# Output tiles multiplied between mixer parts, head statistics a part later in other banks, all residual adds on VectorE

## The edit

In layers 1 to 3 the 12 output tiles are multiplied at the end of parts 7, 8, 11, 12, 13, 15, 16, 17, 19, 20, 22 and 23, in layer 0 at the end of parts 12 to 23, all in banks 6 and 7. Their post-norm, add and pre-norm are put between the parts' work. The head statistics of part p are multiplied in part p + 2 instead of p + 1, and in banks 0 and 1, once these are copied; `ca` gets a third buffer, and the head norms come a part later. All adds are on VectorE, and all roots but those of the first six tiles on GpSimd. In the first layer eight tiles instead of six are transposed by TensorE, VectorE copies them, the parts begin with column tiles 0 and 1 for all four groups, and the loads of weights, vectors and tokens are ordered differently.

```diff
-BURST = 12
-TURNED = 6
+FIRST = 6
+TURNED = 8
...
-    first = [(0, 3), (1, 3), (0, 2), (1, 2), (2, 3), (2, 2), (0, 1), (1, 1), (2, 1), (3, 3), (3, 2), (3, 1),
-             (0, 0), (1, 0), (2, 0), (3, 0)]
-    return first + [(ci, j) for ci in (4, 5) for j in ZORDER]
+    return [(ci, j) for j in ZORDER for ci in (0, 1)] + [(ci, j) for ci in range(2, 6) for j in ZORDER]
...
+MIX_STEPS = [(12, 13, 14, 15, 16, 17, 18, 19, 20, 21, 22, 23)] + [(7, 8, 11, 12, 13, 15, 16, 17, 19, 20, 22, 23)] * 3
+NMIX = 12
+UP_STEPS = {1: 12, 2: 13, 3: 14, 4: 15, 5: 16}
+O_FREED = 6
+UP_POSTS = {0: (11,), 2: (12,), 3: (13,), 4: (14,), 5: (15,), 6: (16,)}
+UP_SQUARES = {0: (10,), 1: (11,), 2: (12,), 3: (13,), 4: (14,), 5: (15,), 6: (16,)}
+UP_NORMS = {0: (9, 10), 1: (11,), 2: (12,), 3: (13,), 4: (14,), 5: (15,), 6: (16,)}
+
+
+def out_tile(l, p):
+    return [(l, "o", t) for t, s in enumerate(MIX_STEPS[l]) if s == p]
+
+
+def out_squares(l, p):
+    return [(l, "o", t) for t in range(NMIX - 2) if MIX_STEPS[l][t + 2] == p]
+
+
+def out_norms(l, p):
+    return [(l, "o", t) for t in range(NMIX - 3) if MIX_STEPS[l][t + 3] == p]
...
+INIT_STEPS = {2: 6, 3: 7, 4: 8, 5: 9, 6: 10, 7: 11, 8: 12, 9: 13, 10: 14, 11: 15, 12: 16}
+
+
+def late_squares(l, p):
     if l == 0:
-        return [("i", 0, t) for t in INIT_IN.get(p, ())]
+        return [("i", 0, INIT_STEPS[p])] if p in INIT_STEPS else []
     return [(l - 1, "d", 15)] if p == 1 else []
 
 
-def ua_post(l, i):
-    return [(l, "o", BURST + i)] if BURST + i < NT else []
-
-
-def ua_late(l, i):
-    return [(l, "o", BURST + i - 1)] if BURST + i <= NT else []
+def late_norms(l, p):
+    return late_squares(l, p - 1) if p else []
...
-DB_PAIRS = (1, 2, 3, 0, 1, 2, 0, 1, 3)
+DB_PAIRS = (1, 2, 3, 1, 2, 0, 1, 2, 3)
+UP_PAIRS = (1, 3, 0, 2)
...
-USES = [("i", 0, t) for t in range(NT)] + POSTS
-USE_AT = {u: i for i, u in enumerate(USES)}
+USES = NORMS
+USE_AT = NORM_AT
...
-        ca = take(368, 2)
+        ca = take(368, 3)
...
-                own(6, A_LN, (l, p))
-                own(7, A_LN, (l, p))
+                own(0, A_LN, (l, p))
+                own(1, A_LN, (l, p))
                 pe.wait_ge(A_SQ, (l, p, 0))
-                pe.i.matmul(bank(6, 0, n), onesblk.ap(0, 128), sqc[p % 2].ap(0, n), start=True, stop=True)
+                pe.i.matmul(bank(0, 0, n), onesblk.ap(0, 128), sqc[p % 2].ap(0, n), start=True, stop=True)
                 pe.wait_ge(A_SQ, (l, p, 1))
-                pe.i.matmul(bank(7, 0, n), ones128.ap(0, 128), sqp[p % 2].ap(0, n),
+                pe.i.matmul(bank(1, 0, n), ones128.ap(0, 128), sqp[p % 2].ap(0, n),
...
-                            pe.wait_ge(D_FIN, (l, PART_AT[l][ci, j], 1))
+                            pe.wait_ge(D_FIN, (l, PART_AT[l][ci, j], 0))
...
+                    z_product(l, p, 0)
+                    z_product(l, p, 1)
+                    z_product(l, p, 2)
+                    if p >= 2:
+                        mean_squares(l, p - 2)
                     if p:
-                        mean_squares(l, p - 1)
+                        pool_mix(l, p - 1)
+                    z_product(l, p, 3)
                     if l == 0 and p == 0:
                         turn(("i", 0, 3), 2)
                         turn(("i", 0, 4), 3)
-                        turn(("i", 0, 5), 0)
-                out_product((l, "o", 0), 0)
+                        turn(("i", 0, 5), 2)
+                    for u in late_norms(l, p):
+                        if by_pe(u):
+                            turn(u, 3)
+                    for u in out_tile(l, p):
+                        out_product(u, 3)
+                mean_squares(l, NPART - 2)
                 pool_mix(l, NPART - 1)
-                out_product((l, "o", 1), 1)
-                mean_squares(l, NPART - 1)
-                out_product((l, "o", 2), 0)
-                out_product((l, "o", 3), 1)
-                k = 2
-                for t in range(4, BURST):
-                    out_product((l, "o", t), k)
-                    k = (k + 1) % 4
+                turn_of = 0
                 for i in range(NPAIR):
                     for t_ in range(2):
-                        ua_pair[l, i, t_] = k
+                        ua_pair[l, i, t_] = UP_PAIRS[turn_of % 4]
                         up_product_a(l, i, t_)
-                        k = (k + 1) % 4
-                    for u in ua_post(l, i):
-                        out_product(u, k)
-                        k = (k + 1) % 4
+                        turn_of += 1
...
-            for t in range(3):
+            for t in range(FIRST):
                 squares_pre(("i", 0, t))
-                if t:
-                    turned_copy(("i", 0, t - 1), t - 1)
-            turned_copy(("i", 0, 2), 2)
             act.wait_ge(VEC_IN, 0)
             act.wait_ge(D_INIT, 0)
             for l in range(L):
+                act.wait_ge(VEC_IN, min(l, 1))
                 for p in range(NPART):
+                    if p:
+                        for u in out_tile(l, p - 1):
+                            squares_post(u)
                     z_copies(l, p)
+                    if p >= 2:
+                        head_logs(l, p - 2)
+                    newest_tap(l, p)
+                    if p >= 2:
+                        head_roots(l, p - 2)
                     if p:
-                        head_squares(l, p - 1)
-                    newest_tap(l, p)
-                    for u in z_late(l, p):
+                        conv_squares(l, p - 1)
+                        pool_squares(l, p - 1)
+                    for u in late_squares(l, p) + out_squares(l, p):
                         squares_pre(u)
-                    if l == 0 and p == 0:
-                        turned_copy(("i", 0, 3), 2)
-                        turned_copy(("i", 0, 4), 3)
-                        turned_copy(("i", 0, 5), 0)
-                    if p:
-                        head_roots(l, p - 1)
-                squares_post((l, "o", 0))
-                head_squares(l, NPART - 1)
-                squares_post((l, "o", 1))
-                head_roots(l, NPART - 1)
-                squares_pre((l, "o", 0))
-                for t in range(2, BURST):
-                    squares_post((l, "o", t))
-                    squares_pre((l, "o", t - 1))
+                for u in out_tile(l, NPART - 1):
+                    squares_post(u)
+                head_logs(l, NPART - 2)
+                head_roots(l, NPART - 2)
+                conv_squares(l, NPART - 1)
+                pool_squares(l, NPART - 1)
...
-                if added(u)[0] is D_ADD:
-                    x = xv[slot_of(u)].ap(0, D, p)
-                    dve.wait_ge(X_IN[slot_of(u)], u)
-                    dve.wait_ge(D_POST, u)
-                    dve.i.tensor_tensor(x, x, tv, ALU.add).then_inc(D_ADD.h, D_ADD.up(u))
+                x = xv[slot_of(u)].ap(0, D, p)
+                dve.wait_ge(X_IN[slot_of(u)], u)
+                dve.wait_ge(D_POST, u)
+                dve.i.tensor_tensor(x, x, tv, ALU.add).then_inc(D_ADD.h, D_ADD.up(u))
+
+            def turned_copy(u, k):
+                a, p = tile_col(u[2])
+                dve.wait_ge(T_MM, u)
+                src = pair(k).rearrange("p (k c) -> p k c", k=KT)[:, :, 0:p]
+                dve.i.tensor_copy(h3[:, :, a:a + p], src).then_inc(D_HT.h, D_HT.up(u))
...
                     if p:
                         older_taps(l, p - 1)
+                    if p >= 3:
+                        head_norm(l, p - 3, 1)
+                    if p:
                         pooling(l, p - 1)
                         conv_gate(l, p - 1)
-                    if p >= 2:
-                        head_norm(l, p - 2, 0)
                     gated_u(l, p)
-                    if p >= 2:
-                        head_norm(l, p - 2, 1)
-                    for u in z_late(l, p):
+                    if p:
+                        for u in out_tile(l, p - 1):
+                            post_norm(u)
+                    if p >= 3:
+                        head_norm(l, p - 3, 0)
+                    for u in late_norms(l, p):
+                        pre_norm(u)
+                        if by_pe(u):
+                            turned_copy(u, 3)
+                    for u in out_norms(l, p):
                         pre_norm(u)
                 older_taps(l, NPART - 1)
+                head_norm(l, NPART - 3, 1)
                 pooling(l, NPART - 1)
                 conv_gate(l, NPART - 1)
+                head_norm(l, NPART - 3, 0)
+                head_norm(l, NPART - 2, 1)
                 head_norm(l, NPART - 2, 0)
-                head_norm(l, NPART - 2, 1)
-                post_norm((l, "o", 0))
-                post_norm((l, "o", 1))
-                head_norm(l, NPART - 1, 0)
-                head_norm(l, NPART - 1, 1)
-                pre_norm((l, "o", 0))
-                for t in range(2, BURST):
-                    post_norm((l, "o", t))
-                    pre_norm((l, "o", t - 1))
```

(137 more changed lines are left out.)

80 lines of the change are left out of this document (40 added, 40 removed).

## What the kernel has to compute

```python
def layer(x, ...):
    h = rmsnorm(x, g_pre_mix)
    z = h @ w_in                          # 1024 -> 2048: v | gb | gc | u, 512 each
    pooled = multiscale_pool(v)           # trailing means over 2, 4, 8, 16 tokens, minus the token
    ya = einsum(pooled, pool_mix) * pool_scale       # 4 groups of 128 channels
    yb = gb * causal_dwconv(gc * u, conv_w)          # 3 taps
    mix = concat(head_rmsnorm(ya, 4, g_pool_out), head_rmsnorm(yb, 8, g_conv_out)) @ w_out
    x = x + rmsnorm(mix, g_post_mix)
    h = rmsnorm(x, g_pre_ffn)
    up = causal_dwconv(h @ w_up, ffn_conv_w)         # 1024 -> 2 x 2816, 3 taps
    f = (silu(up[..., :2816]) * up[..., 2816:]) @ w_down
    return x + rmsnorm(f, g_post_ffn)
```

## Baseline

| what | us |
|---|---|
| device time, median of 3 runs (2878.59 to 2881.53) | 2879.67 |
| that of the profiled execution: span of its slowest core | 2871.7 |
| TensorE busy in it | 2713.1 (94%) |
| VectorE busy | 1873.7 (65%) |
| ScalarE busy | 1376.2 (48%) |
| GpSimd busy | 1162.5 (40%) |

### Its profile

One profiled execution on the slowest core, in us unless ns is written; L12 is line 12 of the kernel. 1 busy time (PEld: TensorE's weight loads), 2 busy tenths in 40 slices (PEclk: granted clock), 3 DMA queues, 4 the chain that ended last, 5 costly groups with the idle time before them and its releaser, 6 DMA issues.

```text
span 2871.7 us, 44555 instructions; the slowest of 8 cores (2853.9 to 2871.7 us)
## 1 busy us (share of the span) xinstructions
PE 2713.1 (94%) x14528; PEld 1427.4 (50%) x14528; DVE 1873.7 (65%) x1924; ACT 1376.2 (48%) x2322; POOL 1162.5 (40%) x1665
## 2 busy tenths in 40 slices
PE   4798999999999799999999989999999989999998
PEld 2453444565465344466556434446645634445653
DVE  3577874675477787377457788557736778746763
ACT  4575442454276544255347644335526754424542
POOL 3353542333355454234245454324315635423431
PEclk8898999999999899999999999999999999999999
DMA  8439764844644994493470887476446097638432
GB/s 194 95 68 237 158 116 108 173 84 75 146 87 94 223 169 77 128 163 68 104 162 27 180 189 143 94 143 126 74 120 143 16 249 155 119 88 169 74 63 79
DMA packets 223187, 357.47 MB, mean 124 GB/s; under 512 B 143664, under 2 KB 144560, under 8 KB 222960
## 3 DMA queue, kind: packets, MB, share of 16 engines
q0 software_dynamic: 45504, 164.12, 34.1%
q1 hardware_dynamic: 177456, 190.50, 25.0%
HBM read 415.79 MB, written 69.84 MB: 169 GB/s over the span
## 4 chain that ended last, share of the span: by engine, by line
PE 79%; DMA 7%; DVE 5%; issue 5%; ACT 2%; POOL 2%; SPq 0%; DVEq 0%; POOLq 0%; ACTq 0%
PE psum_all L620 22%; PE psum_all L656 22%; PE psum_all L639 19%; PE psum_all L555 13%; DMA sb_h<-sb_hs 4%; DMA sb_w<-wts 3%; PE psum_all L597 2%; DVE sb_hs L892 2%; ACT sb_hs L737 1%; POOL sb_w L1081 1%; DVE sb_tp L900 1%; POOL sb_ss L1096 1%; DVE sb_r L974 1%; PE psum_all L568 0%; PE psum_all L576 0%
## 5 line engine op out<-in xcount | busy, mean ns | idle before, releaser
L1199 POOL TENSOR_TENSOR sb_r<-sb_r 128x1024 bf16<-128x1024 f32 (+1 forms) x176 | 439.8, 2499 | 633.1 <-DVE sb_r L989 388.9
L639 PE MATMUL psum_all<-sb_h,sb_w 128*128 128x512 bf16 x2816 | 635.3, 388 | 46.2 <-DVE sb_tp L900 26.6
L656 PE MATMUL psum_all<-sb_h,sb_w 128*128 128x370 bf16 x4224 | 664.0, 320 | 5.2 <-DVE sb_r L989 4.1
L620 PE MATMUL psum_all<-sb_w,sb_r 128*128 128x512 bf16 (+1 forms) x2992 | 647.6, 379 | 0.0
L555 PE MATMUL psum_all<-sb_h,sb_w 128*128 128x368 bf16 (+2 forms) x3072 | 502.6, 318 | 42.6 <-DMA sb_h<-sb_hs 24.3
L656 PEld LDWEIGHTS psum_all<-sb_h,sb_w 128*128 128x128 bf16 x4224 | 412.6, 98 | 256.5 <-issue 8.7
L639 PEld LDWEIGHTS psum_all<-sb_h,sb_w 128*128 128x128 bf16 x2816 | 279.1, 100 | 400.7 <-issue 86.5
L620 PEld LDWEIGHTS psum_all<-sb_w,sb_r 128*128 128x128 bf16 (+1 forms) x2992 | 294.3, 99 | 351.9 <-issue 2.9
L555 PEld LDWEIGHTS psum_all<-sb_h,sb_w 128*128 128x128 bf16 x3072 | 301.5, 99 | 216.7 <-issue 52.6
L892 DVE SCALAR_TENSOR_TENSOR sb_hs<-sb_x,sb_ss,sb_g 128x1024 bf16<-128x1024 f32 (+1 forms) x136 | 246.8, 1815 | 232.7 <-POOL sb_ss L1096 195.4
L900 DVE SCALAR_TENSOR_TENSOR sb_tp<-psum_all,sb_ss,sb_g 128x1024 f32<-128x1024 f32 (+1 forms) x136 | 174.0, 1279 | 280.9 <-POOL sb_ss L1096 269.1
(11 more groups left out here) (69 smaller groups left out, 2064.2 us busy)
## 6 DMA issues: line engine op xcount, KB each, us to landing
sb_w<-wts POOLq DMA_DIRECT2D x312, 512.0 KB, 8.8
res<-sb_x SPq DMA_DIRECT2D x112, 512.0 KB, 5.1
sb_x<-res SPq DMA_DIRECT2D x112, 512.0 KB, 5.4
sb_x<-xp SPq DMA_DIRECT2D x32, 512.0 KB, 5.9
sb_g<-gains SPq DMA_DIRECT2D x17, 512.0 KB, 9.5
yp<-sb_x SPq DMA_DIRECT2D x16, 512.0 KB, 2.9
sb_h<-sb_hs SPq DMA_TRANSPOSE x130, 4.1
res<-sb_x SPq DMA_DIRECT2D x7, 256.0 KB, 24.9
```

What stands on the lines that cost most here:

```text
L620: m = pe.i.matmul(bank(2 * k + hf, 0, 512, p), src[kt].ap(a - base, a - base + p), w.ap(c0, c0 + 512), start=kt == 0, stop=kt == NPAIR - 1)
L639: m = pe.i.matmul(bank(ua_pair[l, i, t_] * 2 + c, 0, 512), w.ap(c0, c0 + 128), hv[kt].ap(512 * c, 512 * c + 512), start=kt == 0, stop=kt = ...
L656: m = pe.i.matmul(bank(k, 0, 370), w.ap(c0, c0 + 128), hv[kt].ap(a - 2, a + 368), start=kt == 0, stop=kt == KT - 1)
L1199: pool.i.tensor_tensor(dst, b_r[:, g:g + n], b_r[:, v:v + n], ALU.mult).then_inc(P_GATE.h, P_GATE.up((l, blk, i)))
```

## Expected

Gains nearly all on TensorE's own chain, which does not run at full pace where the change acts: 76 + 12 + 24 - 30 is 82 us gained, giving 2797 us, between 2766 and 2834.

## On the chip

The edit cost 1.3% of the run time.

The kernel became slower: the median is 2919.68 us against 2880.6 us, and the ratio to the kernel before is 1.0129 with an interval of 1.0112 to 1.0146.

A forecast was written before the change was run, and what follows sets the result against it.

The forecast's parts named there:

- the first step below: Mixers, twelve output tiles in a row behind the parts: 60 us against 41, about 19 us lost per layer, 76 in four.
- a part with a tile takes 8.8 us of TensorE and 8.8 us of VectorE: Mixer parts: 5.4 plus 3.4 us of TensorE; VectorE's 4.0 plus 2.26, 1.28 and 1.23, also 8.8; both full.
- 0.6 us per tile are lost: Mixer parts with a tile: estimated give-back because both engines are full, 30 us over 48 tiles.
- 12 of the 26.6 us: Up products waiting for post-normed banks: 12 of 26.6 us expected to go.
- the 24.3 us stall for transposed tiles in the first layer: First layer: TensorE's stall for transposed tiles expected to go nearly whole, counted as 24 us.
- The way to a slower kernel that I named: Tile parts chained by bank 0/1 statistics and VectorE's queue: 2.7 us extra each, 130 against 112 gained, 2898 us; slower: 0.04.

## Afterwards

### Why the prediction was wrong

The main cause of the slower kernel is the order in VectorE's list, in two places, not the amount of its work. With the order alone changed in the mixer parts the ratio to the kernel before went from 1.0129 to 1.0021, in the first up products alone to 1.0001, with both to 0.9922; no work was added or removed in any of these. This explains the slower kernel, not the whole miss: with both orders mended the gain was 22 us (0.8%), and 82 were forecast. Most of the rest is the first step below.

- That undoing the run of twelve output tiles wins 19 us per layer. This step failed first. I took the rate of one window, 64 matmuls in 20 us, for the whole run; that window held the run's tail and the first stalled up products. By the traces of before, the first to the last matmul of the run took 44 to 49 us where 41 are needed, so 3 to 8 us were to be won, not 19. A whole mixer with its twelve tiles took 180 us before.
- That a part with a tile takes 8.8 us of TensorE and 8.8 us of VectorE, and that 0.6 us per tile are lost. TensorE's sum was right: with the better order a part took 8.88 us. VectorE's was too high: the 2.26 us that I took for a pre-norm is the mean of short and long ones, and those in the mixer take 1.27; with the better order VectorE was busy 16.93 of 20 us, about 7.5 per part, and so had slack. What failed is that I counted busy times and gave their interplay a small flat price. In the kernel after, a part took 9.77 us, with VectorE idle 1.76 us before the gated u while TensorE then waited 0.55 us for the post-norm behind it; and a head norm behind the add held ScalarE 3.27 us, behind which the copies of z came late and stalled the head statistics (35.6 us in all, 12.4 with the better order). The mixers of layers 1 to 3 grew from 180 to 191.5 us each; with the better order they took 176 to 178.
- That 12 of the 26.6 us go in which up products waited for post-normed banks. They grew to 30.3 us, and 36.8 us of waits for VectorE's taps came on top. The diff had moved the post-norm ahead of the first half's taps, and I passed over this line. It made one chain of 12.73 us out of a step that needs 10.2; with the post-norm put back behind the taps the step took 11.27 us and the first up stages fell from between 185.6 and 193.0 us to between 175.6 and 182.7. Part of that may be that the reordering left fewer pre-norms which GpSimd's gate product stretches (last section).
- That the 24.3 us stall for transposed tiles in the first layer goes. Right, and a little more: the first layer's mixer went from 238.8 to 209.8 us. Which of the edits there gave the rest was not tested. It is why the loss is 39 us and not more.
- The way to a slower kernel that I named, statistics in banks 0 and 1 and VectorE's queue chaining the tile parts, was right in its second half, VectorE's queue, for the mixers of layers 1 to 3: 35 of the 57 us that were lost before the first layer's 29 came off. A slower kernel had a chance of 4%. In size it was about 1 us per tile, not 2.7. The banks of the statistics were not at fault by themselves: with the tiles in a row again but the statistics still in banks 0 and 1, the mixers took 180 to 182 us.
- The amount of VectorE's work was not at fault in the mixers: with all of it kept and only its order changed they took 176 to 178 us, less than the 180 of before. Moving the odd tiles' adds back to GpSimd instead left the ratio at 1.0155.

What stays open is the drift between the cores. It goes with slow transposes at the end of the mixers: around the start of the first up stages their longest landing was 5.7 to 7.3 us in the kernel before and 8.0 to 30.0 us in the kernel after, and the fastest core had the fewest late landings. With the twelve tiles in a row again they were gone in layers 1 to 3 (5.8 to 9.3 us), so the spreading brings them; why was not tested. Even with both orders mended the first up stages took 183 to 188 us where 176 to 183 was reached with the order of the up products alone mended, and on the slowest core one wait of ScalarE for a slow transpose was 14.9 us long. The second up stages lost 4 us in all, with 8.0 us of waits for post-normed banks against 0.9 before; that was not tested. Nor was the move of roots to GpSimd by itself; it stays in the kernel with both orders mended, whose mixers took 176 to 178 us.

### What to carry to other kernels

When work is spread into a loop of several engines that each go through a list in order, equal sums of busy time say only what is possible: trace what each instruction releases, and put what frees a bank or a buffer ahead of anything that waits for the same engine, and ahead of work that nobody waits for, such as an add. If two engines wait for each other in turn while both show idle time, change the order before taking work away. Read the rate of a stretch from its first to its last instruction, not from one window at its edge.

### What the runs showed of the hardware

VectorE's pre-norm, with both tensors read from SBUF, takes 1.27 us in the mixers (at 853.84 us in the kernel after) but 3.30 us in an up step, where GpSimd's gate product of 2.35 us starts 0.13 us ahead of it (292.54 and 292.67 us). The difference of 2.03 us is about what was left of the product (2.22 us), so the pre-norm seems to stand still until it ends. The Trainium skill, "SBUF — State Buffer", section "Who interferes with whom", says that a VectorE instruction with two SBUF inputs contends with a GpSimd instruction that reads SBUF, and that the loser of the shared pair is blocked, not slowed; the trace agrees, with 3.30 against 1.27 us.

In the kernel before it goes either way. Where the pre-norm (L892) starts 0.22 us ahead of the product (L1199), it is the product that takes longer:

```profile
1005.53 2.35 POOL L1199 TENSOR_TENSOR sb_r<-sb_r 128x1024 bf16<-128x1024 f32 x1
1005.66 3.30 DVE L892 SCALAR_TENSOR_TENSOR sb_hs<-sb_x,sb_ss,sb_g 128x1024 bf16<-128x1024 f32 x1 [2.47 <-POOL sb_ss L1096]
...
1016.64 1.27 DVE L892 SCALAR_TENSOR_TENSOR sb_hs<-sb_x,sb_ss,sb_g 128x1024 bf16<-128x1024 f32 x1
...
1016.86 3.27 POOL L1199 TENSOR_TENSOR sb_r<-sb_r 128x1024 bf16<-128x1024 f32 x1 [0.40 <-DVE sb_r L978]
```

On the slowest core, in each first up stage, 5 of 10 pre-norms were stretched in the kernel before, 7 of 8 in the kernel after, and 4 of 8 once the post-norm was back behind the taps. In the kernel after the stretched pre-norm stands in the chain that sets the step of 12.73 us. With the better order it hardly shows: of two neighbouring steps in the first layer, the one with a stretched pre-norm took 10.75 us and the one without 10.57. What it costs by itself was not tested.
